# Six weight chunks brought in two transfers, the larger of 120 rows

## The chip, the cores and the metric

The kernel runs on all eight cores of one Trainium2 chip. Each core has five engines with instruction streams of their own (TensorE or PE, VectorE or DVE, ScalarE or ACT, GpSimd or POOL, and SyncE or SP, which here only issues transfers and waits) and sixteen DMA engines, which carry data between the memory (HBM) and the core's SBUF. The metric is the device time of the slowest core in microseconds. Three runs of the kernel before took 691.93, 692.00 and 692.14 us; the median is 692.0.

## The reference

Two layers of a decoder trunk are applied to a prompt of 256 tokens and to eight samples of eight tokens each, with the same weights, all in float32. Cut to what matters:

```
for i in range(DEPTH):                                   # 2 layers, D_MODEL 1024, D_FF 2816
    h = h + 0.5 * rmsnorm(swiglu(rmsnorm(h)))            # first feed-forward
    z = rmsnorm(h) @ w_in                                # one projection to 6144 columns
    m = sum of three gated branches of z (pooling, short convolution, long convolution)
    h = h + rmsnorm(m @ w_o)
    h = h + 0.5 * rmsnorm(swiglu(rmsnorm(h)))            # second feed-forward
    gate = sigmoid(rmsnorm(h) @ w_ple_gate)
    h = h + rmsnorm((p[i] @ w_ple_proj) * gate)
y = rmsnorm(h)
```

Every weight matrix is used once, on few tokens. A core has 64 token rows of its own (and 32 more that lead into them in the first layer), so each core multiplies all the weights with a small block of activations.

## The kernel before, in words

All weights are laid out ahead of time as one stream of 210 chunks, in the order in which they are used. A chunk is 128 rows of 2048 float32 values: 8192 bytes for each of the 128 SBUF partitions, 1 MiB in all, four blocks of 512 columns. The tile `raw` has a ring of 15 slots (`RING`); chunk c goes to slot c mod 15.

SP runs over the chunks in order (the function that begins at L435). Ahead of chunk c it waits until chunk c-4 has landed (L448, `FLIGHT` is 4, so at most four chunks are in flight), and from chunk 15 on until TensorE is done with the chunk that had the slot before (L450, `chunk_done`). Then it issues the whole chunk as one transfer (L456); the last chunk goes as two halves by columns (L453 and L454). Each slot has a semaphore of its own, `raw_in[slot]`, to which a transfer that has landed in full adds 16. `landed(c)` gives the semaphore and the value at which chunk c is there; it is what SP and TensorE wait on:

```
def landed(c):
    return raw_in[c % RING], 16 * (c // RING + 1)
```

A few other loads stand between the chunks: per-layer inputs ahead of chunk 15, and the histories and a small matrix eight chunks ahead of each layer's mixer.

TensorE runs over the same chunks (`blocks`, L534 for the wide matmuls, L515 for the last phase): it waits for the chunk, multiplies its four blocks with the activations `xb`, `mid_main`, `ys` or `xm`, and counts `chunk_done`. ACT, DVE and POOL take the accumulators over, work out norms, gates, convolutions and pooling, and give back the transposed activations of the next phase. The last phase is the gate of the second layer, chunks 206 to 209; ahead of it stands the second down projection of that layer, chunks 195 to 205, after which comes a chain of norm and transposes before `xb` is new.

The order of the work is written out by hand, engine by engine, in one block each. The change touches SP's and `landed`.

Of the kernel before, what the change touches and what calls it, by code (L numbers as in the profile page):

```python
# [26 lines left out]
P = 128  # L27
# [78 lines left out]
NCHUNK = len(CHUNKS)  # L106
# [59 lines left out]
XN = {(L, n): 4 * L + n for L in range(DEPTH) for n in range(4)}  # L166

RING = 15


FLIGHT = 4
# [57 lines left out]
def build(nc, x, x_halo, par, rows_dram, p, pool_w, hist_dram, stream, y, states):  # L229
    with ExitStack() as ctx:  # L230
        def sb(name, cols, dt=F32, where=ctx):
            return where.enter_context(nc.sbuf_tensor(name, [P, *cols], dt))

        def sem(name):
            return ctx.enter_context(nc.semaphore(name))

        raw = sb("raw", [RING, CW])
        xb = sb("xb", [DT, MAIN])
# [62 lines left out]
        x_in, par_in, p_in, pw_in, hist_in = sem("x_in"), sem("par_in"), sem("p_in"), sem("pw_in"), sem("hist_in")  # L301
        raw_in = [sem(f"raw_in{i}") for i in range(RING)]
        chunk_done = sem("chunk_done")
# [53 lines left out]
        def chunk(c, cols=slice(0, CW)):  # L357
            return raw[:, c % RING, cols]

        def landed(c):  # L360
            return raw_in[c % RING], 16 * (c // RING + 1)

        def tiles(j):

# [70 lines left out]
        @block.sync  # L435
        def _(sp):
            for c in range(NCHUNK):
                if c == RING:
                    sp.dma_start(p_raw[:, :, :, :], p.rearrange("p (l k t) -> p l k t", l=DEPTH, t=MAIN)).then_inc(p_in, 16)
                for L in range(DEPTH):  # L440
                    if c == MIX0[L] - 8:
                        if L:
                            for ready in (seg_c, seg_s, seg_a, poolw_done):
                                sp.wait_ge(ready, L)
                        sp.dma_start(hist[:, :], hist_dram[L]).then_inc(hist_in, 16)
                        sp.dma_start(pw[:, :, :], pool_w.rearrange("p (l g d) -> p l g d", l=DEPTH, d=P)[:, L]).then_inc(pw_in, 16)
                if c >= FLIGHT:
                    sp.wait_ge(*landed(c - FLIGHT))  # L448
                if c >= RING:
                    sp.wait_ge(chunk_done, c - RING + 1)  # L450
                if c == NCHUNK - 1:

                    sp.dma_start(chunk(c, slice(0, CW // 2)), stream[c, :, 0:CW // 2]).then_inc(half_in, 16)  # L453
                    sp.dma_start(chunk(c, slice(CW // 2, CW)), stream[c, :, CW // 2:CW]).then_inc(raw_in[c % RING], 16)  # L454
                else:
                    sp.dma_start(chunk(c), stream[c]).then_inc(raw_in[c % RING], 16)  # L456
            sp.wait_ge(y_ready_out, 1)
            sp.dma_start(y[:, 0:BANK // 2], fg[:, 0:BANK // 2]).then_inc(stored, 16)
            sp.wait_ge(stored, 16 * (DEPTH + 2))

        @block.tensor
        def _(pe):
# [36 lines left out]
            def final_blocks(c):  # L499

                if c < NCHUNK - 1:
                    pe.wait_ge(*landed(c))
                for n, b in enumerate(CHUNKS[c]):
                    if c == NCHUNK - 1 and n % 2 == 0:
                        pe.wait_ge(*((half_in, 16) if n == 0 else landed(c)))
                    if b.tile:
                        continue
                    if b.start:
                        wait_before("acc", FINAL)
                        pe.wait_ge(*acc_used(FINAL - 1))  # L510
                    wait_operand(JOBS[b.q], b.k)
                    for part in range(2):
                        for tile in range(2):
                            o = (n + tile) * BANK + part * BANK // 2
                            mm = pe.matmul(final_acc(slice(MAIN * tile, MAIN * (tile + 1)), part), xb[:, b.k, :],  # L515
                                           chunk(c, slice(o, o + BANK // 2)), start=b.start, stop=b.stop, skip_group_check=True)
                        if b.stop and not part:
                            mm.then_inc(final_half, 1)
                mm.then_inc(chunk_done, 1)
# [864 lines left out]
```

## Time and profile before

| | |
|---|---|
| median of 3 runs | 692.0 us (691.93 to 692.14) |
| the profiled execution's own time | 692.58 us |
| its span on core 7, the slowest | 691.0 us |
| spans of the eight cores | 685.3 to 691.0 us |
| busy PE, DVE, ACT, POOL | 522.7, 94.2, 77.9, 73.5 us |
| moved by DMA, mean rate | 225.48 MB, 326 GB/s |
| chain that ended last | 95% DMA |

The profile is one execution, seen on its slowest core. The span goes from the first to the last instruction; the execution's time is 1.6 us longer. Where a view has a DMA share, it is the mean busy share of the core's sixteen DMA engines: 1.00 is all of them busy throughout, and 0.0625 is one of sixteen. A transfer of 128 rows is cut into rows (packets of 8192 bytes), and each DMA engine carries eight of them, one after another. A transfer has landed when all the engines that had a part in it are through with theirs. The profile has no view that tells the sixteen engines apart.

### The profile page before, as it was taken

The page shows a single profiled execution, that of the slowest core. Times are in us where ns is not written, and L with a number is a line of the kernel's source. Part 1 is how long each engine was busy: PE and PEld are TensorE (multiplying, and loading weights), DVE is VectorE, ACT ScalarE, POOL GpSimd, SP SyncE. Part 2 cuts the span into 40 slices and gives each one's busy share as a digit, 9 for nine tenths or more (in the row PEclk, how much of TensorE's full clock was granted, in tenths as well). Part 3 has the DMA queues.
Part 4 walks back from the last instruction along what each step waited for, and adds up shares of the span by engine and source line. Part 5 has one row for each costly group of instructions (what it writes and reads, how often), then busy time and mean ns, then how long its engine had stood idle before and what let it go on. Part 6 is the DMA issues. An engine that isn't in the chain of part 4 may idle for free.

```text
span 691.0 us, 7594 instructions; the slowest of 8 cores (685.3 to 691.0 us)
## 1 busy us (share of the span) xinstructions
PE 522.7 (76%) x2628; PEld 186.2 (27%) x2628; DVE 94.2 (14%) x230; ACT 77.9 (11%) x169; POOL 73.5 (11%) x113
## 2 busy tenths in 40 slices
PE   0999999799988976665887665787667578676665
PEld 0223242323333322221332222232222132122123
DVE  0001010201632100000110000010531110000012
ACT  1011120112300110100011010002120010101001
POOL 1000000003750000000000000002580000000000
PEclk9999999989999999999999999899999999999998
DMA  8999999999999999999999999999999999999992
GB/s 240 336 341 332 339 311 340 327 337 337 331 336 336 339 338 337 337 335 335 338 335 336 333 329 317 318 335 341 335 335 331 334 335 338 341 337 333 338 340 111
DMA packets 32112, 225.48 MB, mean 326 GB/s; under 512 B 3577, under 2 KB 3961, under 8 KB 5323
## 3 DMA queue, kind: packets, MB, share of 16 engines
q1 hardware_dynamic: 31248, 222.54, 96.2%
q10 hardware_dynamic: 827, 2.46, 1.0%
q8 instruction: 22, 0.36, 0.2%
q14 instruction: 15, 0.12, 0.1%
HBM read 223.18 MB, written 1.80 MB: 326 GB/s over the span
## 4 chain that ended last, share of the span: by engine, by line
DMA 95%; PE 2%; issue 1%; DVE 0%; ACT 0%; SPq 0%; POOL 0%; POOLq 0%; DVEq 0%; ACTq 0%
DMA raw<-in_stream 95%; PE ps L515 1%; PE ps L534 0%; PE ps L603 0%; POOL rms L1148 0%; DVE ht L1033 0%; SPq L448 0%; PE ps L625 0%; SPq L450 0%; ACT xm L830 0%; POOLq L230 0%; ACT xm L820 0%; ACT xm L824 0%; DVE var L990 0%; ACT gt L817 0%
## 5 line engine op out<-in xcount | busy, mean ns | idle before, releaser
L534 PE MATMUL ps<-raw,xb 128*64 128x512 f32 (+1 forms) x1184 | 273.0, 587 | 75.0 <-DMA raw<-in_stream 64.1
L534 PEld LDWEIGHTS ps<-raw,xb 128*64 128x64 f32 x1184 | 82.7, 138 | 233.8 <-issue 230.3
L534 PE MATMUL ps<-raw,mid_main 128*64 128x512 f32 x352 | 89.0, 629 | 39.9 <-DMA raw<-in_stream 39.8
L1148 POOL TENSOR_TENSOR rms<-var,minus_half 128x1 f32<-128x1 f32 (+1 forms) x22 | 12.0, 548 | 559.6 <-DVE var L990 559.6
L534 PEld LDWEIGHTS ps<-raw,mid_main 128*64 128x64 f32 x352 | 25.6, 141 | 98.7 <-issue 98.6
L947 DVE TENSOR_TENSOR gs<-ps,sig 128x256 f32<-128x256 f32 (+1 forms) x24 | 9.7, 402 | 259.5 <-ACT sig L778 259.5
L1175 POOL TENSOR_TENSOR prod<-cseg,pars 128x496 f32<-128x496 f32 x32 | 36.8, 1182 | 5.7 <-DVE cc L1070 5.3
L554 PE MATMUL ps<-raw,xh 128*32 128x512 f32 (+1 forms) x288 | 37.2, 594 | 0.0
L744 ACT ACTIVATE z<-ps,rms 128x512 f32<-128x512 f32 (+1 forms) x30 | 19.8, 658 | 133.7 <-PE ps L534 99.3
L534 PE MATMUL ps<-raw,ys 128*64 128x512 f32 x96 | 22.4, 598 | 7.3 <-DMA raw<-in_stream 6.3
L778 ACT ACTIVATE sig<-ps 128x256 f32<-128x256 f32 (+1 forms) x28 | 10.3, 368 | 126.1 <-PE ps L564 125.9
L1070 DVE TENSOR_REDUCE cc<-prod 128x16 f32<-128x496 f32 x32 | 21.0, 666 | 24.5 <-POOL prod L1175 24.5
L1020 DVE TENSOR_TENSOR fg<-ps,gain 128x512 f32<-128x512 f32 x6 | 4.2, 692 | 140.0 <-ACT xm L830 140.0
L625 PE MATMUL ps<-ident,ht 128*128 128x128 f32 x32 | 6.7, 304 | 16.3 <-DMA ht<-in_x 10.4
L830 ACT ACTIVATE xm<-ps 128x512 f32<-128x512 f32 x6 | 3.6, 597 | 135.4 <-PE ps L534 109.8
L564 PE MATMUL ps<-ident,z 128*128 128x128 f32 x112 | 18.8, 288 | 0.0
L564 PEld LDWEIGHTS ps<-ident,z 128*128 128x128 f32 x112 | 11.7, 140 | 22.8 <-issue 22.8
L617 PE MATMUL ps<-ident 128*128 128x128 f32 x112 | 16.0, 286 | 1.8 <-DVE part L1013 1.8
L534 PE MATMUL ps<-raw,xm 128*64 128x512 f32 x64 | 14.8, 598 | 3.3 <-DMA raw<-in_stream 2.1
L617 PEld LDWEIGHTS ps<-ident 128*128 128x128 f32 x112 | 13.6, 191 | 7.6 <-issue 7.6
L554 PEld LDWEIGHTS ps<-raw,xh 128*32 128x32 f32 x288 | 6.0, 110 | 28.7 <-issue 28.3
L863 ACT ACTIVATE gain<-ps 128x512 f32<-128x512 f32 x9 | 5.4, 597 | 68.3 <-PE ps L642 68.3
(124 smaller groups left out, 239.8 us busy)
## 6 DMA issues: line engine op xcount, KB each, us to landing
raw<-in_stream SPq DMA_DIRECT2D x209, 1024.0 KB, 12.5
hist<-in_hist SPq DMA_DIRECT2D x2, 752.0 KB, 14.6
raw<-in_stream SPq DMA_DIRECT2D x2, 512.0 KB, 9.3
out_states<-kept ACTq DMA_DIRECT2D x1, 752.0 KB, 3.3
out_states<-hist ACTq DMA_DIRECT2D x1, 752.0 KB, 4.6
pw<-in_pool_w SPq DMA_DIRECT2D x2, 256.0 KB, 15.3
pars<-in_par ACTq DMA_DIRECT2D x1, 348.5 KB, 15.0
ht<-in_x ACTq DMA_DIRECT2D x1, 256.0 KB, 9.2
```

The costliest lines, as they stand in the source:

```text
L515: mm = pe.matmul(final_acc(slice(MAIN * tile, MAIN * (tile + 1)), part), xb[:, b.k, :], chunk(c, slice(o, o + BANK // 2)), start=b.start, ...
L534: mm = pe.matmul(acc(b.q, slice(MAIN * tile, MAIN * (tile + 1)), to), stationary(j, b.k), chunk(c, cols), start=b.start, stop=b.stop, skip ...
L554: mm = pe.matmul(hacc(b.q, slice(at, at + HALO), to), s, chunk(c, cols), start=b.first_pair, stop=b.last_pair, skip_group_check=True)
L564: mm = pe.transpose(fm(q)[:, k, :], z[:, n % 2, k * P:(k + 1) * P], ident[:, :])
L617: pe.matmul(acc(q, slice(0, P), slice(0, P)), ident[:, :], ident[:, :], start=True, stop=True, skip_group_check=True)
L625: mm = pe.transpose(ps[:, TURNB, k * P:(k + 1) * P], src[:, k * P:(k + 1) * P], ident[:, :])
L744: act.activation(z[:, n % 2, cols], acc(q, slice(0, P), cols), ACT.Copy, scale=scale).then_inc(z_ready, 1)
L778: act.activation(parts(sig, q), right(q) if j.ph == "glu" else left(q), f).then_inc(sig_ready, 1)
L947: after(step(dve.tensor_tensor(g, left(q), parts(sig, q), ALU.mult)))
L1070: dve.tensor_reduce(cc[:, u // PARTS, first:first + MAIN // PARTS], prod[:, n % 2, :].rearrange("p (w k) -> p w k", k=CK), AXIS.X, ALU.add ...
L1148: pool.tensor_tensor(rms[0:rows, r:r + 1], var[0:rows, r:r + 1], minus_half[0:rows, :], ALU.pow).then_inc(rms_ready, 1)
L1175: pool.tensor_tensor(prod[:, n % 2, :].rearrange("p (s r k) -> p s r k", r=SLEN, k=CK), src, w, ALU.mult).then_inc(prod_ready, 1)
```

## The change

Six chunks, those numbered 17, 52, 87, 122, 157 and 192, are no longer issued as one transfer of 128 rows. They come as a transfer of the first 120 rows and, right behind it on the same queue, one of the last 8 rows. By the change's own description, the last of the sixteen DMA engines has no part in these. Both transfers add 16 to the slot's semaphore, so `landed` adds 16 for each such chunk that the slot has had so far. The other 204 chunks are issued as before.

```
+SPARED = tuple(range(17, NCHUNK, 35))
+FEW = 8
...
         def landed(c):
-            return raw_in[c % RING], 16 * (c // RING + 1)
+            return raw_in[c % RING], 16 * (c // RING + 1 + sum(1 for b in SPARED if b <= c and b % RING == c % RING))
...
                     sp.dma_start(chunk(c, slice(CW // 2, CW)), stream[c, :, CW // 2:CW]).then_inc(raw_in[c % RING], 16)
+                elif c in SPARED:
+                    at = c % RING
+                    for r in (slice(0, P - FEW), slice(P - FEW, P)):
+                        sp.dma_start(raw[r, at, :], stream[c, r]).then_inc(raw_in[at], 16)
                 else:
                     sp.dma_start(chunk(c), stream[c]).then_inc(raw_in[c % RING], 16)
```

SP's queue before, chunks 15 to 19; `raw` is the ring of chunks, `in_stream` the weights, and each wait on a `raw_in` is that for the chunk four before:

```order
L456 DMA raw<-in_stream 128x2048 [waits raw_in11,chunk_done]
L456 DMA raw<-in_stream 128x2048 [waits raw_in12,chunk_done]
L456 DMA raw<-in_stream 128x2048 [waits raw_in13,chunk_done]
L456 DMA raw<-in_stream 128x2048 [waits raw_in14,chunk_done]
L456 DMA raw<-in_stream 128x2048 [waits raw_in0,chunk_done]
```

And now, the same chunks:

```order
L465 DMA raw<-in_stream 128x2048 [waits raw_in11,chunk_done]
L465 DMA raw<-in_stream 128x2048 [waits raw_in12,chunk_done]
L463 DMA raw<-in_stream 120x2048 [waits raw_in13,chunk_done]
L463 DMA raw<-in_stream 8x2048
L465 DMA raw<-in_stream 128x2048 [waits raw_in14,chunk_done]
L465 DMA raw<-in_stream 128x2048 [waits raw_in0,chunk_done]
```

Chunk 17 has become two issues; the second waits for nothing, and nothing else has moved. SP has 222 rows instead of 216. The other engines' instructions are the same, but for the value that they wait for on the six slots.

## Rows read from the trace of the kernel before

**Rows 1.** Spans of the cores: us from first to last instruction, mean granted TensorE clock.

```profile
core 0: 688.6 us, clock 0.985
core 1: 689.4 us, clock 0.972
...
core 3: 690.0 us, clock 0.983
...
core 7: 691.0 us, clock 0.981
```

**Rows 2.** The chain that ended last, by engine and by line.

```profile
DMA 95%; PE 2%; issue 1%; DVE 0%; ACT 0%; SPq 0%; POOL 0%; POOLq 0%; DVEq 0%; ACTq 0%
```

**Rows 3.** Waits, SP's queue and TensorE: us in total, times, longest us.

```profile
SPq L448 <- DMA raw<-in_stream: 568.8, 206, 8.2
...
PE ps L534 <- DMA raw<-in_stream: 112.8, 97, 6.6
```

**Rows 4.** Stretches of core 7: busy time by engine, then PEclk, DMA share, GB/s.

```profile
20.00:40.00 20.00, 20.00 (x112) 5.80 (x110) 0.68 (x3) 1.71 (x4) 1.06 (x2) 1.00 1.00 339
...
200.00:300.00 100.00, 76.15 (x359) 28.80 (x357) 12.46 (x30) 9.70 (x20) 2.66 (x7) 0.98 1.00 336
...
540.00:640.00 100.00, 70.47 (x330) 25.43 (x328) 10.19 (x24) 8.67 (x19) 1.10 (x2) 1.00 1.00 336
```

**Rows 5.** The stream's end on core 7, by single microseconds; columns as above.

```profile
672.00:673.00 1.00, 0.49 (x3) 0.33 (x4) 0.76 (x2) 0.15 (x1) 0.00 (x0) 1.00 1.00 410
673.00:674.00 1.00, 0.32 (x4) 0.11 (x4) 0.58 (x2) 0.58 (x2) 0.00 (x0) 1.00 0.46 180
674.00:675.00 1.00, 1.00 (x10) 0.82 (x12) 0.18 (x1) 0.00 (x0) 0.00 (x0) 1.00 0.06 25
675.00:676.00 1.00, 1.00 (x11) 0.53 (x8) 0.00 (x0) 0.00 (x0) 0.00 (x0) 1.00 0.07 29
676.00:677.00 1.00, 1.00 (x10) 0.77 (x12) 0.16 (x1) 0.00 (x0) 0.34 (x1) 1.00 0.06 25
677.00:678.00 1.00, 1.00 (x14) 0.64 (x12) 0.00 (x0) 0.00 (x0) 0.21 (x1) 1.00 0.03 8
```

**Rows 6.** The same near the stream's end, cores 0, 5 and 6 in turn.

```profile
674.00:675.00 1.00, 1.00 (x11) 0.70 (x13) 0.16 (x1) 0.00 (x0) 0.48 (x1) 1.00 0.06 25
...
673.00:674.00 1.00, 1.00 (x12) 0.68 (x10) 0.00 (x0) 0.00 (x0) 0.36 (x1) 1.00 0.14 53
...
671.00:672.00 1.00, 1.00 (x13) 0.66 (x10) 0.00 (x0) 0.00 (x0) 0.55 (x1) 1.00 0.15 61
```

**Rows 7.** The chain's end on core 7: start us, us, what.

```profile
654.19 13.00 DMA raw<-in_stream
...
667.43 1.95 PE ps L534 x8
...
673.99 1.95 PE ps L515 x16
...
676.25 4.92 PE ps L515 x44
...
681.26 0.48 ACT gt L817
```

**Rows 8.** DMA queues: packets, MB, share of 16 engines' span.

```profile
q1 hardware_dynamic: 31248, 222.54, 96.2%
...
q8 instruction: 22, 0.36, 0.2%
q14 instruction: 15, 0.12, 0.1%
```

**Rows 9.** Issues of line 456: ns min/median/max, first and last start; landing times.

```profile
L456 SPq DMA_DIRECT2D raw<-in_stream x209: 327/328/1277, 1.1 to 663.6; - x105
...
DMA to landing us min/median/max: 9.0/12.5/18.9
```

## The prediction

> **What bounds the kernel now.** I read the spans first: eight cores between 685.3 and 691.0 us, core 7 the slowest, cores 3 and 1 at 690.0 and 689.4 [rows 1]. The run that was profiled took 692.58 us, so 1.6 us lie outside core 7's span of 691.0, and it is 0.6 us above the median of 692.0; what I work out against the profiled run is moved down by that 0.6.
>
> Then the chain that ended last: 95% of the span is landings of weight chunks [rows 2]. The waits say the same from both sides: SP's queue stood 568.8 us at its line that lets four chunks be in flight, TensorE 112.8 us for chunks that had not come [rows 3]. So anything that delivers the stream earlier is worth its full length, and the question is only what sets the pace of the stream.
>
> Two things could: the rate at which the memory feeds all sixteen DMA engines together, or one engine that is behind while the others wait for it. The stretches by time separate them. In the middle of the run the sixteen engines are busy to a share of 1.00 and move 336 GB/s, that is 21 GB/s for each; early, before any engine can have fallen far behind, it is 1.00 and 339 GB/s [rows 4]. No share is left that fifteen engines could be waiting with. At the end of the stream the same core moves 410 GB/s at the same share of 1.00 (672 to 673 us), and one engine alone moves 25 GB/s [rows 5], while core 6 is already running out [rows 6]. An engine can go faster than the 21 GB/s that it gets; what holds it there is shared, and falls away when other cores finish. The pace is the common rate, not an engine.
>
> One thing is left that an unequal load does cost. From 674.0 us on, core 7's share is 0.06, 0.07, 0.06 and 0.03: one sixteenth is 0.0625, so a single engine is still carrying rows of the last chunks while fifteen have nothing more to do. It moves 25+29+25+8 = 87 KB there, 10.6 rows of 8 KB, in 0.22 x 16 = 3.5 us [rows 5]. Core 0 ends the same way, cores 5 and 6 with two or three engines (0.14 and 0.15 are 2.2 and 2.4 sixteenths) [rows 6]. No view names the engine. What the end of the program hangs on is a little earlier: the last chunk of the down projection lands at 667.19, then comes a chain of norm and transposes until the last phase's matmuls begin at 673.99, and the gate at 681.26 [rows 7]. An engine that is eleven rows late at the end was late at that landing too, so its lateness is in the time of the run, some 3.5 us of it.
>
> **The change part by part.** *Bytes:* the same 128 rows of a chunk are moved; the rate being common, nothing is gained or lost by who moves them. Term: 0.
>
> *The load of the last engine:* it has no part in six chunks, 6 x 8 = 48 rows fewer. The stream's queue kept sixteen engines busy for 96.2% of the span while it moved 222.54 MB [rows 8]: 0.962 x 16 x 691.0 = 10,636 us, and 8192 B of 222.54 MB is 0.39 us. 48 rows are 18.8 us of that one engine. This is five times the 3.5 us by which any engine is late at the end: if the last engine is the late one, it is cured with much to spare, and the next one is last; if it isn't, nothing is cured. Bounds: from 0 to minus 3.3 us (3.5 less the 87 KB shared by all at 410 GB/s, 0.2 us). If the last engine is late on cores 7 and 3 alone, core 1 is next, at 689.4 instead of 691.0: minus 1.6.
>
> Is it the last one? For it speaks only that some engine is late on every core whose end I read. An unequal fixed load would be the natural reason, and the one to be seen is code: 22 blocks are 0.2% and 15 more 0.1% of sixteen engines' span, 22 and 11 us of one engine [rows 8]. But an engine with 22 us more to do than its neighbours would be 3% slower, the other fifteen would have to wait that long, and the share in the middle would be 0.97, not 1.00 [rows 4]. So the code blocks are spread, or do not hold the stream, and the lateness is small enough to be what is left of many unequal rows, on an engine that may differ from core to core; two or three late ones on cores 5 and 6 fit that better than one marked engine does. I take 0 for this term, and keep minus 3.3 as its end.
>
> The Trainium skill has a rule here, in DMA: Bandwidth & Descriptors, Latency and other measured facts: DMA engines 7 and 15 are usually slower in traces than the rest, though its best guess at a reason belongs to transfers issued by GpSimd, which this stream isn't. By that rule the sum would be the minus 3.3, as far as engine 15 is the later of the two. What this trace has is one late engine on some cores and more on others, with no name.
>
> *The other engines:* eight of them carry one row of the 8-row piece, nine rows instead of eight, six times. If one of these eight is the late one, its lateness grows by 0.39 us at each; fifteen others are then that much ahead, the common rate goes on, and what reaches the end is at most one such row since the last of the six is 13 chunks before the landing at 667.19. Bounds: 0 to 6 x 0.39 = 2.3 us; I take 0, nearest to the share of 1.00.
>
> The same skill page, in Why a DMA increments its semaphore by 16 and not by 1, says that a transfer takes the largest number of engines up to sixteen that divides its rows, the lowest-numbered ones: fifteen for 120, eight for 8. By that engines 0 to 7 have the ninth row, engine 7 among them, which the first rule calls slow too. The sum by it would lie inside the bounds above; no run so far shows a transfer of 120 rows.
>
> *SP's queue:* six more issues at 0.33 us [rows 9], 2.0 us in all, in front of the next chunk's wait. They lie beside the 568.8 us that this queue waits; its next issue needs the landing of the chunk four before it, and a chunk takes 12.5 us from issue to landing [rows 9]. Uncovered they would cost those 2.0 us. *Waits:* TensorE's and SP's wait for a spared slot has 16 more in its target from there on and comes true with the later of the two pieces; no wait is added. PE, ACT, DVE and POOL run what they ran.
>
> Sum: 692.6 - 0.6 + 0 + 0 + 0 = 692.0 us, no change that can be measured; a measurement of this kernel tells about 0.2%, 1.4 us, from nothing.
>
> **The rivals.** *B, the last engine is the late one.* Then chunks land up to 3.3 us earlier at the end, the last phase's matmuls begin at 670.7 instead of 673.99, run their 7.2 us to 677.9, and the stream, ending near 674, is not late for them. All slow cores: 688.7; cores 7 and 3 alone: 690.4. For it: a single engine at the end of cores 7 and 0. Against: nothing marks it, and more than one on cores 5 and 6.
>
> *C, the ninth row is paid.* In each spared chunk eight engines have 9/8 of the work, the chunk lands a row later, the four-in-flight rule passes that on to the issue four chunks later, and no slack takes it up: 6 x 0.39 = 2.3 us, 694.3. It decides if a late engine is among those eight on the slowest core and the common rate does not make up for it. For it: SP waits for a landing 206 times [rows 3], so the slowest engine of each chunk is waited for. Against: the share of 1.00, by which the others' idling is too short to show.
>
> *D, the late engine costs the stream as well.* A share printed as 1.00 may hide half a percent; over some 650 us of stream that is 3.3 us, on top of B: 692.0 - 3.3 - 3.3 = 685.4. For it only the rounding.
>
> *E, the change doesn't do what it says:* the 120 rows are dealt out otherwise, and the last engine keeps a part. Then the time is that of no change, and this adds to the forecast.
>
> **How the numbers follow.** No change, with E: 0.52, with a range of its own of 691.0 to 693.0. B 0.24, C 0.18, D 0.06. B's lesser form at 690.4 is still faster by 0.23%; all of C is slower by more than 0.2%. So faster 0.30, same 0.52, slower 0.18. The range reaches to B's 688.7 and C's 694.3; D and the outer parts of B and C are left out.
>
> **What would show it.** In the profile after, the share by single microseconds at the end of the stream: still 0.06 for some 3 us means that another engine is late, as I expect on most cores; a drop from 1.00 to 0 within a microsecond on cores 7 and 3, with the chain's landing 1.6 to 3.3 us earlier, is B. Stretches of the middle at 335 to 337 GB/s support the common rate; 338 or more would be D, and 334 or less with longer times to landing around the six chunks C. The forecast is wrong if the middle of the run changes its rate, or if the lone engine is gone on all slow cores.

## The result, and the profile after

Four runs of the changed kernel took 708.71 to 712.22 us, median 709.49; the kernel before, run beside it, 691.96. The ratio is 1.0255, 95% interval 1.0232 to 1.0279: 17.5 us slower, 2.9 us for each of the six divided chunks. Forecast were 692.0 us and at most 694.3.

In the profiled execution all eight cores are longer than before (696.0 to 707.2 us for 685.3 to 691.0); core 2 is now the slowest. The loss is not the same on every core: in another of the four executions cores 0 and 2 took 688.2 and 689.0 us while core 7 took 707.5. Spans in us, with the granted clock:

```profile
core 2: 707.2 us, clock 0.966
...
core 4: 707.1 us, clock 0.932
...
core 7: 696.0 us, clock 0.980
```

The page of the changed kernel, core 2: the rate in 40 equal slices of 17.7 us; the stream's queue (packets, MB, share of sixteen engines' span) and the code blocks; the chain that ended last, by engine:

```profile
GB/s 241 336 340 280 339 329 338 330 338 342 281 325 331 344 335 342 271 333 335 338 343 336 297 308 317 336 329 339 341 294 314 336 337 343 341 291 329 322 342 113
...
q1 hardware_dynamic: 31290, 222.54, 96.1%
...
q8 instruction: 22, 0.36, 0.2%
...
DMA 95%; PE 2%; issue 1%; DVE 0%; SPq 0%; ACT 0%; POOL 0%; POOLq 0%; DVEq 0%; ACTq 0%
```

The reader is to see six dips, 280, 281, 271, 297, 294 and 291 GB/s, at nearly even distances: these are the slices of the six divided chunks. The bytes are the same 222.54 MB, the engines are as busy as before (96.1% for 96.2%, [rows 8]), and the chain is still landings [rows 2]. So no engine stands idle; busy engines move less.

The queue carries 42 packets more than before. The Trainium skill, DMA: Bandwidth & Descriptors, Why a DMA increments its semaphore by 16 and not by 1, has each engine in a transfer end it with a write of its own, fifteen engines for 120 rows and eight for 8: 6 x (15 + 8 - 16) = 42, and this trace agrees.

Waits on core 2 of the changed kernel (us in total, times, longest); the issues of the divided chunks (ns min/median/max, first and last start); landing times of the others:

```profile
SPq L453 <- DMA raw<-in_stream: 581.2, 206, 7.0
...
PE ps L543 <- DMA raw<-in_stream: 126.9, 102, 5.4
...
L463 SPq DMA_DIRECT2D raw<-in_stream x12: 312/349/654, 53.0 to 626.3; - x12
...
DMA to landing us min/median/max: 8.7/12.5/18.8
```

SP and TensorE wait 12 and 14 us longer than on core 7 in [rows 3]; an issue costs 0.35 us, and the median time to landing over the whole run is that of [rows 9]. Around the first divided chunk it is not: the other chunks that core 2 issues between 50 and 75 us land after 14.4 us in the median, 12.5 on the same core before. The first divided chunk, 17, is issued at 53.0 us, behind three others. Around it, on core 2 (busy time by engine, PEclk, DMA share, GB/s):

```profile
58.00:60.00 2.00, 2.00 (x14) 0.35 (x12) 0.00 (x0) 0.00 (x0) 0.00 (x0) 1.00 0.97 352
60.00:62.00 2.00, 2.00 (x12) 0.51 (x16) 0.00 (x0) 1.75 (x3) 0.00 (x0) 1.00 1.09 274
62.00:64.00 2.00, 2.00 (x14) 0.49 (x8) 0.00 (x0) 0.00 (x0) 0.00 (x0) 1.00 0.97 225
64.00:66.00 2.00, 2.00 (x16) 0.56 (x13) 0.00 (x0) 0.00 (x0) 0.00 (x0) 1.00 1.08 233
66.00:68.00 2.00, 2.00 (x17) 1.36 (x17) 1.00 (x3) 0.66 (x2) 0.00 (x0) 1.00 0.98 188
68.00:70.00 2.00, 2.00 (x16) 0.35 (x14) 0.33 (x2) 0.00 (x0) 0.00 (x0) 1.00 0.93 258
70.00:72.00 2.00, 2.00 (x12) 0.53 (x16) 0.00 (x0) 0.00 (x0) 0.00 (x0) 1.00 1.04 434
72.00:76.00 4.00, 4.00 (x24) 0.83 (x20) 0.00 (x0) 1.78 (x3) 0.00 (x0) 1.00 1.03 365
```

The same core of the kernel before:

```profile
64.00:66.00 2.00, 2.00 (x18) 1.16 (x18) 0.00 (x0) 0.30 (x1) 0.00 (x0) 1.00 1.00 348
66.00:68.00 2.00, 2.00 (x12) 0.74 (x11) 1.34 (x4) 0.36 (x2) 0.00 (x0) 1.00 1.00 336
```

For ten microseconds the sixteen engines, all busy, move 188 to 274 GB/s. At 336 GB/s they would have moved 1.0 MB more, 3.0 us of stream; then they go at 434 and 365 and take back 0.9 us. That is a net loss of 2.1 us here, near the 2.9 that the six cost on the mean. The question for the experiments is why a busy engine is slow while such a chunk is carried.

The stream's end on core 2, by single microseconds, still has the lone engine of [rows 5], a share of one sixteenth:

```profile
690.00:691.00 1.00, 0.81 (x8) 0.71 (x10) 0.37 (x2) 0.00 (x0) 0.00 (x0) 1.00 0.16 66
691.00:692.00 1.00, 1.00 (x12) 0.54 (x7) 0.00 (x0) 0.00 (x0) 0.00 (x0) 1.00 0.06 25
692.00:693.00 1.00, 1.00 (x10) 0.78 (x10) 0.16 (x1) 0.00 (x0) 0.14 (x1) 1.00 0.06 25
```

### The profile page after: what moved, and what is told of

The parts are those of the page before. It is cut to its first block, busy times and chain, and to the rows that moved or that the text cites. A ratio compares the mean times of both kernels' runs of the same rounds, so it can differ in the third digit from the quotient of the medians.

```text
span 707.2 us, 7600 instructions; the slowest of 8 cores (696.0 to 707.2 us)
## 1 busy us (share of the span) xinstructions
PE 530.2 (75%) x2628; PEld 187.3 (26%) x2628; DVE 93.1 (13%) x230; ACT 77.8 (11%) x169; POOL 73.2 (10%) x113
## 3 DMA queue, kind: packets, MB, share of 16 engines
q1 hardware_dynamic: 31290, 222.54, 96.1%
## 4 chain that ended last, share of the span: by engine, by line
DMA 95%; PE 2%; issue 1%; DVE 0%; SPq 0%; ACT 0%; POOL 0%; POOLq 0%; DVEq 0%; ACTq 0%
DMA raw<-in_stream 95%; PE ps L524 1%; PE ps L543 0%; PE ps L612 0%; POOL rms L1157 0%; DVE ht L1042 0%; SPq L453 0%; PE ps L634 0%; SPq L455 0%; SPq L463 0%; ACT xm L839 0%; POOLq L235 0%; ACT xm L833 0%; ACT xm L829 0%; DVE var L999 0%
## 5 line engine op out<-in xcount | busy, mean ns | idle before, releaser
L543 PE MATMUL ps<-raw,xb 128*64 128x512 f32 (+1 forms) x1184 | 279.7, 601 | 84.9 <-DMA raw<-in_stream 79.4
L573 PE MATMUL ps<-ident,z 128*128 128x128 f32 x112 | 18.8, 288 | 0.0
L573 PEld LDWEIGHTS ps<-ident,z 128*128 128x128 f32 x112 | 11.7, 140 | 22.8 <-issue 22.8
## 6 DMA issues: line engine op xcount, KB each, us to landing
raw<-in_stream SPq DMA_DIRECT2D x203, 1024.0 KB, 12.5
```

What stands on the lines that cost most here:

```text
L543: mm = pe.matmul(acc(b.q, slice(MAIN * tile, MAIN * (tile + 1)), to), stationary(j, b.k), chunk(c, cols), start=b.start, stop=b.stop, skip ...
L573: mm = pe.transpose(fm(q)[:, k, :], z[:, n % 2, k * P:(k + 1) * P], ident[:, :])
```

## The experiments

All edits are to the six chunks of the change unless said otherwise; each run was timed in three rounds beside the kernel before on the same chip, whose median lies between 681 and 692 us from chip to chip. So ratios are compared, and us are the ratio's excess times that median; expectations that name a time in us go by a kernel before of about 692 us. Where a chunk comes in one transfer again, `landed` counts it as the kernel before does.

**Two transfers, but divided by columns.**

```
-                    for r in (slice(0, P - FEW), slice(P - FEW, P)):
-                        sp.dma_start(raw[r, at, :], stream[c, r]).then_inc(raw_in[at], 16)
+                    for r in (slice(0, CW // 2), slice(CW // 2, CW)):
+                        sp.dma_start(raw[:, at, r], stream[c, :, r]).then_inc(raw_in[at], 16)
```

> The six chunks come as two transfers of 128 rows by 1024 columns instead of 120 and 8 whole rows. The change cost 17.5 us, 2.9 us for each of the six chunks, and while one of them is carried the sixteen engines are busy to about 1.0 and move only 190 to 235 GB/s. Theory M (the way a transfer of 120 rows is dealt out to the engines makes them collide): 128 rows are dealt out as before, so 691 to 693 us. Rival S (two issues and two completions for one chunk are what costs): 705 to 710 us, as with the change. Rival K (fifteen engines have to carry what sixteen did, and eight of them a ninth row): all sixteen have equal parts again, 691 to 693 us.

Measured 1.0029 (1.0014 to 1.0044), 2.0 us, just above what theory M and rival K had. Two transfers instead of one, of 128 rows each, cost a ninth of the change. On core 3 of this run:

```profile
60.00:62.00 2.00, 2.00 (x12) 0.53 (x10) 0.00 (x0) 0.73 (x2) 0.00 (x0) 1.00 0.96 254
62.00:64.00 2.00, 2.00 (x16) 0.34 (x12) 0.00 (x0) 1.03 (x2) 0.00 (x0) 1.00 0.90 234
64.00:66.00 2.00, 2.00 (x16) 0.60 (x16) 0.00 (x0) 0.00 (x0) 0.00 (x0) 1.00 1.05 410
```

There is a short dip here too, but it is won back at once; core 5 of the same run has none. What makes this one was not tested.

**Other divisions by rows.** 112 and 16 rows, in which each of sixteen engines can have an equal part; and 64 and 64:

```
-FEW = 8
+FEW = 16        # the first; 64 in the second
```

> The six chunks come as 112 rows and 16 rows. Both numbers are multiples of sixteen, so all sixteen engines have a part in both, seven rows and one row each. Rival K (unequal load on the engines): no cost, 691 to 693 us. Rival S (two transfers for one chunk): 705 to 710 us. Theory M (rows dealt out otherwise than with 128 rows collide): it still costs, 698 to 712 us, and the rate drops around the six chunks.

> The six chunks come as twice 64 rows, four rows for each of sixteen engines. Rival K: 691 to 693 us. Rival S: 705 to 710 us. Theory M: if it is the target rows that collide, 64 rows reach only half of SBUF, so the engines that write it share half of its ways in; some cost, 1 to 2 us for each chunk, 697 to 704 us.

Measured 1.0216 (1.0192 to 1.0239) and 1.0276 (1.0258 to 1.0295), 15 and 19 us. Equal shares do not help, so the ninth row of eight engines is not the cost. The 64 rows cost more than expected.

**The large piece alone.** The 8-row piece is left out; those rows keep old weights.

```
-            return raw_in[c % RING], 16 * (c // RING + 1 + sum(1 for b in SPARED if b <= c and b % RING == c % RING))
+            return raw_in[c % RING], 16 * (c // RING + 1)
...
-                    for r in (slice(0, P - FEW), slice(P - FEW, P)):
+                    for r in (slice(0, P - FEW),):
```

> The six chunks come as the transfer of 120 rows alone; the last 8 rows of each stay what the slot held before, so that part of the weights is not loaded. It tells the larger piece from the smaller. Theory M with the cost in the 120 rows: 704 to 709 us. If the cost is in the piece of 8 rows, or in having two pieces (rival S): 690 to 693 us.

Measured 1.0230 (1.0205 to 1.0255), 16 us. The interval overlaps that of the change: nearly all of the cost is in the 120-row piece, not in the second transfer. Of the 1.7 us between the two, 1.2 would be the 0.39 MB that are not moved here.

**Eight pieces of 16 rows, four of 32.** `landed` adds 16 for each piece.

```
-FEW = 8
+FEW = 16        # the first; 32 in the second
...
-                    for r in (slice(0, P - FEW), slice(P - FEW, P)):
+                    for r in (slice(i, i + FEW) for i in range(0, P, FEW)):
```

> The six chunks come as eight transfers of 16 rows. Splits by rows cost 15 to 20 us whatever the number of engines, a split by columns 2 to 3; while row pieces are carried the engines are busy to about 1.0 and the rate is some 220 GB/s, 14 GB/s for each where a lone engine moves 25, so about two share what one has otherwise. Theory D (what is shared is the way into SBUF: rows of one transfer that stand close together go through the same way, and the sixteen engines of a 16-row transfer stand on 16 rows only): twice as many share as with 64 rows, so about 25/4 = 6 GB/s for each engine, 100 GB/s, 10.5 us instead of 3.1 for a chunk: 720 to 745 us. Theory H (what is shared is on the memory's side, by the distance between the rows that the engines read at a time): 16 neighbouring rows of 8 KB are 128 KB in one piece, nothing makes that worse than 64 rows: 700 to 712 us. Rival S (each further transfer costs the same): 42 more issues instead of 6, 17.5 x 7 = 120 us.

> The six chunks come as four transfers of 32 rows, two rows for each of sixteen engines. Theory D: 32 rows side by side; by the Trainium skill, SBUF, State Buffer, Door 1, they reach as many ways in as 64 rows do, half of all. So as with 64 rows: 705 to 716 us. If each halving of the rows halved the ways in, 720 to 740. Theory H: 700 to 712. Rival S: 18 more issues, some 740 us.

Measured 1.0206 (1.0181 to 1.0231) and 1.0261 (1.0221 to 1.0302), 14 and 18 us. My expectation for the 16 rows by theory D, which went by four engines at one place all the time, was far too high: 14 us on a kernel of 692 is 706, in the range of theory H, the memory's side, which the next pair puts to the test. Nor does the number of transfers count: eight cost no more than two. Every division by rows tried costs 14 to 19 us.

**Is it the source?** The six chunks read every second row of two chunks (other weights, so the results are others), once in one transfer of 128 rows, once in 120 and 8.

```
+                    far = stream[c:c + 2].rearrange("a (q two) n -> (a q) two n", two=2)[:, 0, :]
...
+                    sp.dma_start(raw[:, at, :], far).then_inc(raw_in[at], 16)     # the first
+                        sp.dma_start(raw[r, at, :], far[r]).then_inc(raw_in[at], 16)     # the second
```

> The six chunks come as one transfer of 128 rows, but read every second row of two chunks, so the rows in memory are 16 KB apart instead of 8 KB; these six chunks hold other weights. Theory D: the target is as before, no cost: 690 to 693 us. Theory H: a distance that the engines' reads are not laid out for, some cost, 695 to 710 us; no cost here alone does not clear it.

> 120 and 8 rows as in the change, read every second row of two chunks (16 KB apart); these six chunks hold other weights. Theory D: the target rows are those of the change, so its cost, 704 to 712 us. Theory H: the distance between what the engines read at a time is doubled; if that distance is what hurts, another cost than the change's, either under 700 or over 718 us.

Measured 0.9999 (0.9988 to 1.0010) and 1.0234 (1.0206 to 1.0262): doubling the distance between the rows in HBM neither costs nor helps, where theory H had another cost than the change's for the second. The 120 rows on core 2:

```profile
62.00:64.00 2.00, 2.00 (x15) 0.50 (x11) 0.00 (x0) 0.00 (x0) 0.00 (x0) 1.00 1.02 209
64.00:66.00 2.00, 2.00 (x20) 1.16 (x18) 0.00 (x0) 0.21 (x1) 0.00 (x0) 1.00 1.08 180
```

**No SBUF at all.** The chunks go to a scratch tensor in HBM, as 128 rows and as 120 and 8; the slots keep old weights.

```
+    aside = nc.dram_tensor("aside", (len(SPARED), P, 2 * CW), F32, kind="Internal").ap()
...
-                        sp.dma_start(raw[r, at, :], stream[c, r]).then_inc(raw_in[at], 16)
+                        sp.dma_start(aside[SPARED.index(c), r, 0:CW], stream[c, r]).then_inc(raw_in[at], 16)
...
-                    for r in (slice(0, P - FEW), slice(P - FEW, P)):
+                    for r in (slice(0, P),):     # the first of the two alone
```

> The six chunks are read as before, in one transfer of 128 rows of 8 KB each, but written into a scratch tensor in HBM instead of SBUF (rows 16 KB apart there); the six slots of raw keep old weights, so those results are stale. This is the control for the next run: same bytes, same rows, no way into SBUF. Both theories: 0 to +12 us against the kernel before (HBM is written as well as read, 6 MB in all), and in the stretch of 58 to 70 us of a core at least 270 GB/s. If a chunk runs at 220 GB/s or less here already, this pair tells nothing.

> The same scratch tensor in HBM, but each of the six chunks as 120 rows and 8 rows; six slots of raw keep old weights, so those results are stale. Theory W (the pieces are slow because, with any count of rows but 128, engines meet at the same ways into SBUF): no SBUF, no cost; within 3 us of the 128-row version into HBM. Theory G (a transfer of 120 rows is slow by the way it is dealt to the engines, wherever it lands): 12 to 18 us longer than the 128-row version into HBM, with a dip to 240 GB/s or less in the chunk's stretch.

Measured 1.0325 (1.0306 to 1.0343) and 1.0321 (1.0299 to 1.0343), 22 us each. There is no difference between them, as theory W has it, but the control is slow itself. 128 rows into HBM, core 6:

```profile
60.00:62.00 2.00, 2.00 (x11) 0.48 (x8) 0.00 (x0) 1.46 (x3) 0.00 (x0) 1.00 1.03 188
62.00:64.00 2.00, 2.00 (x14) 0.50 (x14) 0.00 (x0) 0.29 (x1) 0.00 (x0) 1.00 0.89 180
```

By the condition set beforehand (220 GB/s or less) the pair decides nothing between theories W and G.

**Twelve chunks instead of six**, into SBUF again:

```
-SPARED = tuple(range(17, NCHUNK, 35))
+SPARED = tuple(range(17, NCHUNK, 17))
```

> Twelve chunks instead of six in 120 and 8 rows (chunks 17, 34, ... 204), into SBUF as in the change. A fixed price of 2.9 us for each (17.5 / 6): +35 us, 32 to 39, 1.046 to 1.056 of the kernel before, and twelve dips in the stretches. If the cost is not the chunk's own but something that one change of pattern sets off (the engines' order after the first piece, say), clearly less: +17 to +25 us.

Measured 1.0550 (1.0513 to 1.0586), 38 us, 3.1 for each. On the slowest core the price adds up chunk by chunk. It is not paid by every core: in the profiled execution core 1 took 722.1 us, cores 4 and 7 688.0 and 688.1, where the cores of the kernel before took 678.8 to 684.5 in the executions that are compared. The dips are there on all three. Around the fourth divided chunk core 1 falls to 197 GB/s and then makes up for it at 401 and 391 GB/s for 8 us; core 4 falls to 180 and then moves 410 to 416 for 12 us. So what a dip costs in the end also hangs on how long a core can go faster afterwards, and why cores differ in that was not found.

**The same 64 rows, to two places.** One transfer of 64 rows for each of the six chunks, into partitions 0 to 63 or 32 to 95; the other rows keep old weights.

```
-                    for r in (slice(0, P - FEW), slice(P - FEW, P)):
+                    for r in (slice(0, 64),):     # the first; slice(32, 96) in the second
```

> Each of the six chunks is carried by one transfer of 64 rows, into partitions 0 to 63; the other 64 rows of the slot keep old weights, so those results are stale. 6 x 0.5 MB less are read, which at 336 GB/s is 9.4 us less. Theory W (sixteen engines meet at half of the ways into SBUF: by the port map of the Trainium skill, SBUF - State Buffer, Door 1, partitions 0 to 63 lie behind eight of the sixteen ports): 64 rows cost what 128 do or more, -3 to +3 us against the kernel before, with a stretch at 250 GB/s or less around 60 to 68 us. Theory N (every count of rows but 128 is slow, wherever it lands): the same as the next run, within 2 us of it. Theory C (it is the second transfer or the changed row dealing of the following chunks): -9 us or so, also the same as the next run.

> The same with partitions 32 to 95: the same 64 rows a transfer, the same one transfer for each of six chunks, the same bytes, four rows for each engine; only where in SBUF they land differs (the remaining rows are stale). By the same port map the sixteen groups of four partitions from 32 to 95 lie behind sixteen different ports. Theory W: no dip, -6 to -10 us against the kernel before, 6 us or more below the run into partitions 0 to 63. Theory N: within 2 us of the run into partitions 0 to 63. If both are near -9, what the change costs needs the second transfer.

Measured 1.0035 (1.0024 to 1.0047), 2.4 us slower than the kernel before, and 0.9864 (0.9839 to 0.9888), 9.3 us faster. The bytes saved are the same. Core 1, the slowest of the run with partitions 0 to 63:

```profile
60.00:62.00 2.00, 2.00 (x12) 0.55 (x16) 0.00 (x0) 1.75 (x3) 0.00 (x0) 1.00 0.86 139
62.00:64.00 2.00, 2.00 (x14) 0.48 (x8) 0.00 (x0) 0.00 (x0) 0.00 (x0) 1.00 1.03 213
64.00:66.00 2.00, 2.00 (x15) 0.52 (x12) 0.00 (x0) 0.00 (x0) 0.00 (x0) 1.00 1.03 225
66.00:68.00 2.00, 2.00 (x17) 1.36 (x17) 0.97 (x3) 0.66 (x2) 0.00 (x0) 1.00 0.93 356
68.00:70.00 2.00, 2.00 (x16) 0.35 (x14) 0.37 (x2) 0.00 (x0) 0.00 (x0) 1.00 1.02 426
```

And the same core with partitions 32 to 95:

```profile
60.00:62.00 2.00, 2.00 (x12) 0.52 (x16) 0.00 (x0) 1.75 (x3) 0.00 (x0) 1.00 0.98 373
62.00:64.00 2.00, 2.00 (x14) 0.48 (x8) 0.00 (x0) 0.00 (x0) 0.00 (x0) 1.00 1.05 344
64.00:66.00 2.00, 2.00 (x16) 0.56 (x13) 0.00 (x0) 0.00 (x0) 0.00 (x0) 1.00 1.01 356
```

Same number of rows to a transfer, same count of transfers, same bytes, same distance between rows in HBM: the partitions differ, and with them go the dip and 11.7 us. That rules out "any count but 128 is slow" and is what theory W said beforehand. One other thing differs, which was not tried by itself: which rows of the chunk are read, 0 to 63 or 32 to 95.

It also gives the size. At a share of 1.03 and 213 GB/s an 8 KB row takes an engine 1.03 x 16 x 8192 / 213 = 634 ns, in the burst at 426 GB/s and 1.02 it takes 314: half the speed, as it would be for two engines at one way in. The trace's packets of this core, one by one, show that it is every row, and not a few late ones: of the 141 rows of 8 KB that begin between 60 and 66 us none takes less than 507 ns, and half take 627 or more. Between 30 and 50 us 72% take 330 ns or less, and with partitions 32 to 95 70% do so between 60 and 66 us as well.

A dip need not cost time. Core 7 falls to 201 GB/s with partitions 0 to 63, then moves 401 to 426 from 64 to 72 us, and ends at 668.5 us, with partitions 32 to 95 at 667.9.

The Trainium skill, SBUF — State Buffer, Door 1: The DMA port swizzle, puts partitions 0 to 63 behind eight of sixteen ports, since 32 further on is the same port; by its map the sixteen groups of four from 32 to 95 lie behind sixteen different ones. Its 27.2 GB/s for a port would be an estimate of 218 GB/s for eight, and core 1's 213 and 225 agree; its 139 in the first two microseconds lies below.

**The lone engine, by transfers in flight.** Two runs of the kernel before without divided chunks: two in flight in the last twelve chunks, and six throughout.

```
+                flight = FLIGHT if c < NCHUNK - 12 else 2     # the first
-FLIGHT = 4
+FLIGHT = 6     # the second
```

> The kernel before (no chunk divided), but in the last twelve chunks two transfers in flight instead of four. Theory L (at the end one engine is late by as much as four transfers in flight let it be, and the stream's last microseconds are its alone): the lone engine's stretch at the end shrinks from about 4 to 5 us to 2 or 3, the time falls by 1 to 3 us, 0.996 to 0.999. Theory F (two in flight do not keep sixteen engines busy, as a landing takes 9 us at least): the last twelve chunks run slower, by 0.3 to 1 us each, +3 to +12 us in all.

> The kernel before with six transfers in flight instead of four, no chunk divided. Theory L (the late engine's lag at the end is as large as the transfers in flight allow; the rate is not short of transfers): 0 to +4 us, with a longer lone stretch at the end. Theory F (two in flight at the end cost 4.9 us, and four are still a little short at times): -1 to -5 us, rate above 340 GB/s in most slices of the page.

Measured 1.0079 (1.0053 to 1.0104), 5.4 us, and 1.0058 (1.0036 to 1.0080), 4.0 us: both slower than four in flight throughout. With six, core 4 at the stream's end:

```profile
662.00:664.00 2.00, 1.14 (x10) 0.85 (x8) 1.15 (x4) 0.00 (x0) 0.55 (x1) 1.00 0.63 254
664.00:666.00 2.00, 1.32 (x11) 0.92 (x12) 0.76 (x2) 0.72 (x2) 0.00 (x0) 1.00 0.14 59
666.00:668.00 2.00, 2.00 (x20) 1.32 (x17) 0.16 (x1) 0.00 (x0) 0.14 (x1) 1.00 0.06 23
668.00:670.00 2.00, 2.00 (x22) 1.30 (x19) 0.00 (x0) 0.00 (x0) 0.41 (x1) 1.00 0.04 14
670.00:672.00 2.00, 2.00 (x22) 1.33 (x20) 0.00 (x0) 0.00 (x0) 0.00 (x0) 1.00 0.99 406
```

For 6 us, from 664 to 670, two engines or one are all that work, against some 3.5 us in [rows 5]; core 0 has the same stretch, cores 2 and 3 have more engines at work in it. With two in flight cores 0 and 4 show such a stretch for 2 us (shares of 0.09 and 0.15). On these cores the lateness is larger with more transfers in flight, which fits lateness that gathers row by row better than one engine with a fixed extra load, without showing it. No version that loads all the weights beats the kernel before.

## Why the prediction was wrong, step by step

**Bytes: the step that failed.** "The rate being common, nothing is gained or lost by who moves them. Term: 0." The term measured 17.5 us, and the sum had no bound for it. Its premise was read from stretches in which every transfer has 128 rows [rows 4]; the prediction itself says that no run so far shows one of 120, and yet gave that transfer the rate of the others without a price from either side. In its place the runs showed that the rate is not common to all shapes: while a divided chunk is carried, busy engines move 188 to 274 GB/s instead of 336. It is the division by rows that does it (the 120 rows alone cost 16 us, two column halves 2.0), and of the two transfers of 64 rows the one into partitions 0 to 63 has the dip and the one into 32 to 95 has not.

A sentence of the Trainium skill, SBUF — State Buffer, "Can I just issue two DMAs to hit both halves?", would have been a rival: "The only way to hit all 16 ports is one transfer spanning all 128 partitions." The table under Door 1 there has 328 GB/s for 128 partitions and 196 for 64; by these figures, as an estimate, 1 MiB takes 2.2 us longer, 13 us for six. The prediction weighed two rules on the engines and none on where they write. In the run into partitions 32 to 95 the measurement differs from the sentence and decides: 64 rows there show no dip.

Not shown is how the 120 rows come to collide. No view tells which engine carries which row, so that in a 120-row transfer, too, engines meet in pairs is inferred from its rate (188 to 274 GB/s, like the 64 rows' 139 to 225), from its packets (half of the 8 KB rows that core 2 begins between 62 and 66 us take 586 ns or more, for 309 between 30 and 50 us) and from the 64-row pair, not seen. Why 16-row pieces cost no more than the others stays open, as theory D had four engines at one place there, and so does the short dip of the division by columns.

**What the common rate is.** The prediction took 410 GB/s at the stream's end [rows 5] for a sign that a limit shared by the cores had fallen away. The changed kernel makes that doubtful. At 70 to 72 us cores 1, 3, 5 and 6, in turn:

```profile
70.00:72.00 2.00, 2.00 (x14) 0.48 (x8) 0.00 (x0) 0.00 (x0) 0.00 (x0) 1.00 1.05 438
...
70.00:72.00 2.00, 2.00 (x16) 0.33 (x12) 0.00 (x0) 0.00 (x0) 0.00 (x0) 1.00 1.02 426
...
70.00:72.00 2.00, 2.00 (x12) 0.48 (x8) 0.00 (x0) 0.00 (x0) 0.00 (x0) 1.00 1.03 430
...
70.00:72.00 2.00, 2.00 (x16) 0.58 (x16) 0.00 (x0) 0.00 (x0) 0.00 (x0) 1.00 1.02 422
```

Cores 0, 2 and 7 show 438, 434 and 430 in that stretch, core 4, later out of its dip, 377: 424 GB/s for each on the mean. If these bursts fall together, a limit on what the cores get together cannot be 336 GB/s for each. That they do is not shown, since each core's stretches are counted from its own first instruction. What holds the stream at 336 was not found.

**The last engine's load: 0, bounds to minus 3.3.** Not separable under a loss of 17.5 us. A lone engine is still there at the end, as the prediction said, and relief of up to 18.8 us of one engine's rows has bought nothing that shows. The Trainium skill's rule on engines 7 and 15 was neither borne out nor refuted: no view names the engine.

**The ninth row: 0, bounds to 2.3.** Leaving the 8-row piece out takes 0.25% off, 1.7 us, bytes included, with intervals that overlap; equal shares of 112 rows still cost 15 us. Within its bounds. Rival C had the right signs, "334 or less" in the middle and longer times to landing around the six chunks: 200 to 300 us on core 7 is down from 336 to 329, and around chunk 17 a landing takes 14.4 us instead of 12.5. But its price was an eighth of the loss, since it counted a row more for some engines and not every row at about half speed.

**SP's queue and the waits: 0.** As forecast: twelve issues at 0.35 us beside 581 us of waiting.

Rivals B and D, both faster, did not come. E did not either: two pieces were carried, with the 42 extra packets that fifteen and eight engines account for. The prediction's own condition for being wrong, a changed rate in the middle of the run, is the one that was met.

## What to carry to other kernels

Before a large load is divided, ask which partitions each part covers, not only how many bytes and engines it has: here every division of 1 MiB by partitions cost 2.3 to 3.2 us, a division by columns 0.3. Where part of the partitions is enough, try another window of the same size: 64 rows cost nothing extra at 32 to 95 and 2 us a transfer at 0 to 63. And a shape that no row of the trace shows needs a bound of its own, above all where all engines are busy throughout, since a busy share of 1.00 doesn't tell how fast they work: on core 2 shares of 0.98 and 1.04 stood beside 188 and 434 GB/s.

## What the runs showed of the hardware that was not expected

Half the rows can cost more than the whole: 64 rows into partitions 0 to 63 made the kernel 2.4 us slower than 128 rows did. After a slow stretch seven of the eight cores go at 422 to 438 GB/s for two microseconds, well above their usual 336. While 128 rows went from HBM to HBM the core moved 180 to 193 GB/s. The engines' lateness at the end of the stream was larger with six transfers in flight than with four, and two in flight over the last twelve chunks cost more than they saved.
